# Attention scores on half of the array's rows per head, two query classes at once, and a new split of the PSUM banks

## The edit

A head's queries of two classes (128 of them) are now the stationary operand, on 64 rows of the array; the other head does the same on the other 64 rows. One unit of scores is a class pair: both heads against one run of eight key tiles (1024 keys), in two halves of 512, each into a PSUM bank of its own, so that scores hold banks 4 to 7. The masks, exponentials and transposes still work on four units of 128 rows and seven tiles; a unit is now one head and two classes. From the block v(0, 1) on the projections have two banks in place of three, and the transposes' ring has banks 3 and 2; the weighted sum takes a place in that ring. The steps of TensorE, and the order on ScalarE and VectorE, are moved to fit, and y's and w_out's high and low parts are made at other places in that order. `low_y` and `high_y` go beside the second k block; `low_out(0)` and `low_out(1)` go behind the last scaling. The first two output steps are done by halves of the tokens.

```diff
+        b.bank = b.n % PROJ_RING if b.n < switch else (b.n - switch + (blocks[switch - 1].bank == 0)) % 2
...
+    def in_bank(self, key):
+
+        return 3 if not self.bank(key) else 4 if self.at[key] < self.moved else 2
...
             pair_block("v", j, 1)
+            turn_p(j, 0)
             step("score", j, 1)
-            turn_p(j, 0)
+            turn_p(j, 1)
             pair_block("v", j, 2)
             step("turn_v", j, 1)
-            step("score", j, 2)
-            turn_p(j, 1)
+            step("turn_v", j, 2)
             n = PAIR_BLOCK["g", j, 0].n
             step("part", n, 0)
             step("part", n, 1)
-            step("turn_v", j, 2)
-            step("score", j, 3)
             step("turn_v", j, 3)
             step("part", n, 2)
             step("part", n, 3)
             turn_p(j, 2)
-        step("project", 0)
+        step("project", 0, [0])
+        step("project", 1, [0])
         turn_p(PAIRS - 1, 3)
-        step("project", 1)
+        step("project", 0, [1])
+        step("project", 1, [1])
         step("weigh", PAIRS - 1)
...
                     passes = ((q_hi, keys_hi, True, False), (q_hi, keys_lo, False, False), (q_lo, keys_hi, False, True))
-                    own = OWN_TILES * P
                     for q, keys, first, last in passes:
-                        pe.matmul(front_ps[:, 0:own], q[:, a, :], keys[:, a:a + 3:2, :], start=first, stop=last)
-                    for q, keys, first, last in passes:
-                        pe.matmul(front_ps[:, own:FRONT], q[:, a, :], keys[:, NEAR_TILE:NEAR_TILE + 2, :], start=first, stop=last)
-                        ins_ = pe.matmul(back_ps, q[:, a, :], keys[:, NEAR_TILE + 2:, :], start=first, stop=last)
+                        for half in range(2):
+                            at = RUN_AT[a] + half * RUN // 2
+                            for head in range(2):
+                                r = slice(head * HEAD_DIM, (head + 1) * HEAD_DIM)
+                                ins_ = pe.matmul(score_ps[head][:, half, :], q[r, a, :], keys[r, at:at + RUN // 2, :],
+                                                 start=first, stop=last)
                     ins_.then_inc(scored, 1)
...
+                    for b in range(2):
+                        r, at = slice(b * CQ, (b + 1) * CQ), (FAR_IN_RUN[a] + b) * P
+                        dve.tensor_tensor_reduce(out=p[r, 0:P], in0=seen[r, at:at + P], in1=masks[r, a, 0:P], scale=1.0,
+                                                 scalar=3e38, op0=ALU.add, op1=ALU.min, accum_out=front_min[n % 2][r, :])\
+                            .then_inc(front_masked, 1)
+                    dve.wait_ge(front_masked, 2 * (n + 1))
+                    at = SHARED_IN_RUN[a] * P
+                    dve.tensor_tensor_reduce(out=p[:, P:WIDE], in0=seen[:, at:at + SHARED * P], in1=masks[:, a, P:WIDE], scale=1.0,
+                                             scalar=front_min[n % 2], op0=ALU.add, op1=ALU.min, accum_out=row_min[n % 2]).then_inc(masked, 1)
...
+                    keep_v(j, 0)
                     exponentiate(j, 0)
                     if j:
                         high_attn(j - 1)
-                    keep_v(j, 0)
+                    exponentiate(j, 1)
                     take_v(j, 1)
+                    if j == PAIRS - 1:
+                        high_out(0)
                     keep_back_p(j, 0)
-                    exponentiate(j, 1)
-                    take_v(j, 2)
-                    if j in Y_PAIR:
-                        high_y(Y_PAIR.index(j))
-                    keep_v(j, 1)
                     keep_back_p(j, 1)
                     exponentiate(j, 2)
+                    exponentiate(j, 3)
+                    take_v(j, 2)
+                    keep_v(j, 1)
                     keep_v(j, 2)
```

More of the change, by code:

```diff
@@ L67 @@
 OWN_TILES = 2
+NEAR_TILES = N_KEYS - NEAR_TILE
+PARITIES = 2
+MIDDLE_KEYS, NEAR_KEYS, RUN = (2, 8), 3, 8
+RUN_AT = (0, 3)
+FAR_IN_RUN, SHARED_IN_RUN = (0, 6), (2, 0)
+SHARED = 6
 FRONT_TILES, BACK_TILES = 4, 3
@@ L145, in all_blocks @@
     blocks = [Block(n, t, tb) for n, (t, tb) in enumerate(order)]
+    switch = next(b.n for b in blocks if (b.kind, b.i, b.tb) == ("v", 0, 1))
+    uses = [0] * PROJ_RING
+    for b in blocks:
+        b.bank = b.n % PROJ_RING if b.n < switch else (b.n - switch + (blocks[switch - 1].bank == 0)) % 2
+        b.use = uses[b.bank]
+        uses[b.bank] += 1
     for b in blocks:
@@ L246, in step @@
             self.steps.append(what)
-            if what[0] in ("turn_u", "turn_item", "turn_v", "turn_p_back", "turn_p_front"):
+            if what[0] in ("turn_u", "turn_item", "turn_v", "turn_p_back", "turn_p_front", "weigh"):
                 self.ring.add(what)
+            if what == ("score", 0, 0):
+                self.ring.moved = len(self.ring.at)
         def behind(n):
@@ L387, in build @@
         minus_half = small[:, 0:LT * GROUPS]
-        row_min, row_sum, row_inv, front_min = (small[:, 4 + i:5 + i] for i in range(4))
+        row_min, row_sum, row_inv, front_min = ((small[:, 4 + i:5 + i], stat[:, 0, i:i + 1]) for i in range(4))
         zeros = small[:, 8:12]
@@ L452, in build @@
         proj = [ps[:, r, :] for r in range(PROJ_RING)]
-        turn = [ps[:, 3 + r, :] for r in range(2)]
         ps_dt = ps[:, 5, :]
@@ L460, in build @@
         y_sums = ps[:, 6, BACK:BACK + LT * X_TILES].rearrange("p (c i) -> p c i", c=LT)
-        front_ps, back_ps = ps[:, 5, 0:FRONT], ps[:, 6, 0:BACK]
+        score_ps = [ps[:, 4 + 2 * h:6 + 2 * h, :] for h in range(2)]
         consts_made, rows_loaded, w_row_in = sem("consts_made"), sem("rows_loaded"), sem("w_row_in")
@@ L525, in key_moves @@
         def key_moves(room, bank, tb):
-            near = room[:, NEAR_TILE:, :].rearrange("p t (m e) -> p (t m) e", e=2)
+            near = room[:, NEAR_KEYS:NEAR_KEYS + NEAR_TILES, :].rearrange("p t (m e) -> p (t m) e", e=2)
             if tb == 0:
-                return [(far_tiles(room), bank.rearrange("p (m a b) -> p a b m", a=2, b=2))]
+                classes = bank.rearrange("p (m b a) -> p a b m", a=PARITIES, b=2)
+                far = (RUN_AT[a] + FAR_IN_RUN[a] for a in range(PARITIES))
+                return [(room[:, at:at + 2, :], classes[:, a, :, :]) for a, at in enumerate(far)]
             if tb == 1:
-                return [(room[:, 2:4, 0:MIDDLE], bank[:, 0:2 * MIDDLE].rearrange("p (m c) -> p c m", c=2)),
+                first, last = MIDDLE_KEYS
+                return [(room[:, first:last + 1:last - first, 0:MIDDLE], bank[:, 0:2 * MIDDLE].rearrange("p (m c) -> p c m", c=2)),
                         (near[:, :, 1], bank[:, 2 * MIDDLE:])]
@@ L542, in turn_bank @@
         def turn_bank(key):
-            return turn[RING.bank(key)]
+            return ps[:, RING.in_bank(key), :]
         def by_slot(room, i, half):
@@ L664, in probs_t_free @@
             if j and a == 0:
[L665 to L671, removed]
+                wait_turn(eng, ("weigh", j - 1))
+        out_ps = [[ps[:, 4 + 2 * c + n, :] for n in range(2)] for c in range(LT)]
         with nc.Block() as block:
@@ L1132, in gating @@
                 def gating(j):
-                    dve.wait_ge(weighed, j + 1)
+                    key = ("weigh", j)
+                    wait_turn(dve, key)
                     wait_taken(dve, PAIR_BLOCK["g", j, 0])
-                    dve.scalar_tensor_tensor(
-                        out=view_cols(mix_row(late, KT, j)), in0=weighed_ps.rearrange("p (c i) -> p c i", c=CLASSES), scalar=0.5,
-                        in1=view_cols(gate[:, :]), op0=ALU.mult, op1=ALU.mult).then_inc(gated, 1)
+                    for a in range(PARITIES):
+                        ins_ = dve.scalar_tensor_tensor(
+                            out=view_cols(mix_row(late, KT, j))[:, a, :, :],
+                            in0=turn_bank(key)[:, a * P:(a + 1) * P].rearrange("p (b i) -> p b i", b=2), scalar=0.5,
+                            in1=view_cols(gate[:, :])[:, a, :, :], op0=ALU.mult, op1=ALU.mult)
+                    ins_.then_inc(turn_read[RING.bank(key)], 1)
                 def make_gate(j):
@@ L1156, in low_q @@
                     dve.wait_ge(q_hi_made, j + 1)
[L1157 to L1161, removed]
+                    for a in range(PARITIES):
+                        ins_ = dve.scalar_tensor_tensor(
+                            out=by_class(q_lo[:, :, :])[:, a, :, :], in0=view_cols(proj[b.bank][:, 0:LOC])[:, a, :, :],
+                            scalar=-HEAD_DIM ** -0.5, in1=by_class(q_hi[:, :, :])[:, a, :, :].bitcast(F32), op0=ALU.mult,
+                            op1=ALU.subtract)
                     ins_.then_inc(proj_read[b.bank], 1)
@@ L1204, in _ @@
                             low_k(j, tb)
+                            if tb == 1 and j in Y_PAIR:
+                                low_y(Y_PAIR.index(j))
                         gating(j - 1)
@@ L1208, in _ @@
                         sum_y()
[L1209 to L1219, removed]
```

(106 more changed lines are left out.)

67 lines of the change are left out of this document (28 added, 39 removed).

## The program it belongs to

```python
u = rms_norm(hid, norm_pre_w)
proj = einsum('bsd,de->bse', u, w_in)       # q, k, v, gate: 1024 columns each; z, xbc, dt
# 16 heads of 64; patterns (window, dilation): (128,1), (512,4), (2048,16)
for window, dilation in DILATED_PATTERNS:
    scores = q . k over keys t, t-d, ..., t-window      # softmax per pattern
attn = sum_p softmax(lse)_p * o_p
attn = attn * silu(g_attn)
y = gated_group_rms_norm(mamba2(xbc, dt), z)
out = einsum('bse,ed->bsd', concat(attn, y), w_out)
return hid + rms_norm(out, norm_post_w)
```

## Baseline

| what | value |
| --- | --- |
| median of 3 runs | 832.46 us |
| the profiled execution's time | 833.66 us |
| its span on the slowest core | 831.9 us (cores 824.0 to 831.9) |
| TensorE matmuls busy | 792.1 us, 95% |
| VectorE, ScalarE, GpSimd busy | 405.4, 357.7, 192.7 us |
| chain that ended last | TensorE 88%, VectorE 5% |
| mask and minimum, 128x512 (L1109) | 690 ns each |
| exponential, 128x896 (L1483) | 1046 ns each |
| high part of a weight tile, ScalarE (L1252) | 1049 ns each |
| low part of a weight tile, GpSimd (L772) | 2459 ns each |

### One profiled run, no edit

How to read it: one execution, slowest core, us unless ns; L and a number is a source line. 1 busy time by engine, 2 the same in 40 slices (tenths; PEclk the granted TensorE clock), 3 DMA queues, 4 the chain that set the end, 5 groups by cost and what they waited for, 6 DMA issues and landing times.

```text
span 831.9 us, 11978 instructions; the slowest of 8 cores (824.0 to 831.9 us)
## 1 busy us (share of the span) xinstructions
PE 792.1 (95%) x4767; PEld 680.8 (82%) x4767; DVE 405.4 (49%) x673; ACT 357.7 (43%) x704; POOL 192.7 (23%) x139
## 2 busy tenths in 40 slices
PE   2789999999999999999999999998999999999897
PEld 2567787888888888888898888988888898989785
DVE  4586586556656656565342332415234241413554
ACT  5656453356356355464442433424243242513442
POOL 3583022203213123123322113231211222121001
PEclk9999999999999999999999999999999999999999
DMA  8421020101101101102352311111111111116901
GB/s 232 152 84 45 1 76 26 52 1 51 52 0 52 51 1 51 26 26 54 127 36 74 100 41 51 52 51 28 49 42 36 52 52 51 29 48 187 292 3 50
DMA packets 68750, 51.69 MB, mean 62 GB/s; under 512 B 4252, under 2 KB 63320, under 8 KB 68440
## 3 DMA queue, kind: packets, MB, share of 16 engines
q1 hardware_dynamic: 68520, 49.88, 21.1%
q0 software_dynamic: 176, 1.05, 1.2%
HBM read 48.83 MB, written 2.10 MB: 61 GB/s over the span
## 4 chain that ended last, share of the span: by engine, by line
PE 88%; DVE 5%; SPq 2%; issue 2%; ACT 1%; POOL 1%; DMA 1%; DVEq 0%; POOLq 0%; ACTq 0%
PE ps L1617 20%; PE ps L1619 20%; PE ps L1618 20%; PE ps L1801 3%; PE ps L1655 3%; PE ps L1638 2%; PE ps L1819 2%; DVE conv_out L897 2%; PE ps L1775 2%; PE ps L1844 2%; PE ps L1845 2%; PE ps L1846 2%; PE ps L1729 1%; PE ps L1772 1%; SPq L679 1%
## 5 line engine op out<-in xcount | busy, mean ns | idle before, releaser
L1617 PE MATMUL ps<-u_hi,w_hi 128*128 128x512 f32 (+3 forms) x928 | 339.7, 366 | 1.1 <-POOL w_lo L772 1.1
L1619 PE MATMUL ps<-u_hi,w_lo 128*128 128x512 f32 (+3 forms) x928 | 330.2, 356 | 0.0
L1618 PE MATMUL ps<-u_lo,w_hi 128*128 128x512 f32 (+3 forms) x928 | 329.2, 355 | 0.0
L772 POOL TENSOR_TENSOR w_lo<-w_raw,w_hi 128x1024 fp32r<-128x1024 f32 x50 | 123.0, 2459 | 518.7 <-ACT w_hi L1252 518.7
L1619 PEld LDWEIGHTS ps<-u_hi,w_lo 128*128 128x128 f32 x928 | 175.8, 189 | 23.7
L1617 PEld LDWEIGHTS ps<-u_hi,w_hi 128*128 128x128 f32 x928 | 176.6, 190 | 22.3 <-issue 1.3
L1618 PEld LDWEIGHTS ps<-u_lo,w_hi 128*128 128x128 f32 x928 | 176.5, 190 | 20.7
L897 DVE SCALAR_TENSOR_TENSOR conv_out<-conv_in,taps,conv_out 128x512 f32<-128x512 f32 (+1 forms) x132 | 119.9, 909 | 15.6 <-ACT conv_out L1293 12.3
L1305 ACT ACTIVATE tanh<-conv_out 128x512 f32<-128x512 f32 (+1 forms) x44 | 26.4, 599 | 95.4 <-DVE conv_out L897 95.4
L1109 DVE CUSTOM_DVE_ANT_0 probs<-ps,front_masks 128x512 f32<-128x512 f32 x32 | 22.1, 690 | 80.4 <-PE ps L1775 80.4
L1150 DVE TENSOR_TENSOR keys_lo<-ps,keys_hi 128x320 fp32r<-128x320 f32 (+2 forms) x32 | 15.8, 516 | 85.7 <-ACT keys_hi L1425 85.7
(11 more groups left out here) (206 smaller groups left out, 1015.3 us busy)
## 6 DMA issues: line engine op xcount, KB each, us to landing
w_raw<-in_w_in SPq DMA_DIRECT2D x52, 512.0 KB, 3.8
late<-in_w_out SPq DMA_DIRECT2D x16, 512.0 KB, 9.3
x_tok<-in_x SPq DMA_DIRECT2D x14, 512.0 KB, 8.1
x_tok_last<-in_x SPq DMA_DIRECT2D x2, 512.0 KB, 7.4
front_masks<-in_masks SPq DMA_DIRECT2D x1, 1024.0 KB, 4.7
y_d<-y POOLq DMA_DIRECT2D x1, 1024.0 KB, 14.9
late<-y_d SPq DMA_DIRECT2D x1, 1024.0 KB, 8.0
x_res<-in_x SPq DMA_DIRECT2D x1, 1024.0 KB, 12.9
```

Source lines behind the costliest of these rows:

```text
L772: pool.tensor_tensor(w_lo[t % LOW_RING][:, :, :], w_raw[t % LOW_RING][:, :, :], w_hi[t % HIGH_RING][:, :, :].bitcast(F32), ALU.subtract).t ...
L1617: pe.matmul(dst, hi[:, kk, :], u_of[kk], start=(kk == 0), stop=False)
L1618: pe.matmul(dst, hi[:, kk, :], u_of[KT + kk], start=False, stop=False)
L1619: last = pe.matmul(dst, lo[:, kk, :], u_of[kk], start=False, stop=(kk == KT - 1))
```

## Timing with the edit

Faster: a run takes 1.4% less time than it did.

The changed kernel takes 820.65 us against 832.33 us before, a ratio of 0.986 (95% interval 0.984 to 0.988): 11.7 us faster. The profiled execution has a span of 818.7 us on core 6, and 816.9 to 818.7 us over the cores (before: 824.0 to 831.9). Four runs stand behind the 820.65 us, three of 820.4 to 820.8 and one of 840.3: in a few executions here the cores of a die showed a lower clock and took longer, and where such a run would distort a median (two of the experiments), the undisturbed times are given and called so.

The account below looks back on a forecast made before the run. The prediction took TensorE, busy 95% of the span, as the bound. From 832.5 us it took 18 for scores and 2 at the end, and added 4 of waits: 816 us, range 809 to 823.

Parts of the forecast that it names:

- 0.88 for faster: Whole kernel: the chance given that the changed kernel is faster than before; slower had 0.08.
- 0.04 for same: Whole kernel: the chance given that the time stays the same as before.
- halves of the rows overlap as halves of the columns seem to: Score matmuls: two heads on different rows and banks run side by side; otherwise 5.5 us a pair and 838 us in all.
- The size of it: Scores: a pair of heads falls from 5.0 us to 12 x 0.23 = 2.8 us, 18 us less over eight pairs.
- The wait in each pair: TensorE waits for ScalarE's copy that frees a transpose bank, at 8 against 7.5 us: 0.5 us per pair, 4 in all.
- TensorE's waits were small: Kernel before: TensorE busy 95% of the span and hardly waiting from 440 us on, so its own steps set the time.
- The end: First output step: it waited 2.2 us before; its operands are ready earlier, so about 2 us more go.
- Two projection banks in place of three: Projections: two banks should be enough, since a block lasts longer than its copies; no time added.

## Afterwards

### Why the prediction was right in its direction and range, and where its steps missed

The forecast was 816 us with 809 to 823 as the range; measured were 820.65 us, 11.7 us less than the 832.33 us before. The main cause of the gain is that the score matmuls of two heads, each on 64 of the array's 128 rows, run side by side. With both heads' matmuls on the same 64 rows, and their number, size, order and banks kept, the kernel took 841.7 us: the overlap is worth 21 us, and without it the change would have been a loss of 9 us. Against the kernel before, the scores became 15.5 us shorter, but 10.2 us of that were given back inside the pairs, and other parts of the change added to it. The forecast's sum came out 5 us too low only because larger errors partly cancelled, which is luck. Its chances did not fit its own range either: if faster means by more than 2%, that is below 815.8 us, the forecast of 816 stood at the border and most of the range above it, and 0.88 for faster against 0.04 for same was far too sure. The gain is 1.4%.

- **Do halves of the rows overlap as halves of the columns seem to?** Yes. The inference from the weighted sums (0.115 us for an instruction that streams 256 columns through half of the array's columns, as long as 128 columns of a transpose) held: 12 matmuls of 512 columns pass in 1.60 us, and in 3.00 us when they share their rows. The Trainium skill, "TensorEngine Tiling (Array Packing)", section "Key Properties", states that tiles operate independently; the trace agrees, with 0.47 us for four matmuls on two halves against 0.93 us on one.
- **The size of it.** Twelve times 0.23 us, 2.8 us a pair, was the forecast; 3.19 us were measured, against 5.13 us before. That is 1.94 us a pair, 15.5 us in all, not 18. The term left out the cost of going over from the full array to halves of its rows and back. With 15 of the units cut in two a pair took 47.72 us in place of 46.97, which is 0.37 us for each additional visit. The same page and section of the Trainium skill state that a change of tiling mode drains TensorE; the trace agrees in so far as it has a cost at both ends of a visit, with the first two matmuls taking 0.33 us in place of 0.24 and the full array's transposes coming 0.32 us after the last two.
- **The wait in each pair.** The forecast had 0.5 us a pair, 4 us in all, for a copy that frees a transpose bank behind two exponentials on ScalarE. No pair but the first waited for that bank. The wait that came stands at the transposes of v: 0.83 us of idle time, and 1.06 us a pair from start to start. The new order puts these transposes right behind the block that they turn, and ScalarE begins the copy of that block only behind the second exponential: the block's last matmul ended by 571.66 us, the copy began at 572.23, the transposes at 572.71. With these transposes half a gate block later the kernel took 813.3 to 813.6 us. So the forecast had the late queue right and the step that meets it wrong: it counted back from the bank, and did not ask of each step of TensorE where its newest operand is made. Another 0.2 us a pair went to steps beside the units of scores. Together 10.2 us were given back in eight pairs, where 4 were forecast.
- **A wait not foreseen.** In the first pair TensorE waits up to 4.0 us for a transpose bank (by core: 0 to 4.0 us), and on the three cores with the longest waits it ran at the lower clock for a while after. ScalarE frees the bank behind a weight's high part, and that weight lands 13 us after its issue, where the median transfer takes 4.3 us. The late landing is not new: in the kernel before one weight of this stretch took 12.2 us on core 6, and no wait of TensorE came of it; the new order on ScalarE made it one. With the copy put first the wait was gone on every core and the kernel took 818.65 us. The three cores that begin their pairs last waited 0 to 1.0 us and still ended at 817.1 to 818.4 us, so the wait cost the slowest core some 2 us and not 4.
- **A gain not in the sum.** y's high and low parts stood between the scores of two pairs and made those 2.4 us longer than the others, 50.04 us against 47.64. That stood in the trace before, as 2.4 us of waits of the scores for VectorE and 2.0 us of waits for a transpose bank, both in these two pairs; the forecast used only that TensorE's waits were small, and its sum has no term for y. Moving y's parts alone, in the kernel before, gave 826.8 us in place of 832.3, 4.8 us of it in these two periods.
- **The end.** 2 us were forecast, for a wait of 2.2 us ahead of the first output step. The stretch from the seventh weighted sum to the eighth went from 42.42 to 38.26 us on core 6; 0.67 us of that is what every pair gains, so 3.5 us are the end's. The wait went, and with it the lower clock behind it: output matmuls came 0.43 us apart until 780 us, where the ordinary distance is 0.23. On the three cores that had the same wait and kept the full clock before (0, 2 and 3), this stretch took 40.8 us, so there the end gained about 1.9 us, as forecast.

The ledger of core 6, from its first scores to its eighth weighted sum (368.6 us before, 360.5 after), against the forecast:

| part | forecast, us | core 6, us |
| --- | --- | --- |
| scores of eight pairs | -18 | -15.5 |
| given back inside the eight pairs | +4 | +10.2 |
| y's parts between the scores of two pairs | no term | -4.8 |
| first pair: 3.8 of wait, 1.7 of slow clock | no term | +5.5 |
| the end | -2 | -3.5 |
| sum | -16 | -8.1 |

The slowest core's time fell by more than that, 11.7 us, because the wait of the first pair falls on the cores that begin early: cores 0, 2 and 7, which begin last in the kernel after and had at most 1.0 us of it, need 11.0 to 12.4 us less from their first scores to their end. When a core begins its scores, 409.4 to 415.9 us before and 409.7 to 414.8 after, varies from core to core in both kernels; that core 6 began 4.9 us earlier after the change lies within that spread. Two projection banks in place of three made no wait that a trace shows, as forecast.

### What to carry to other kernels

When a contraction is only 64 deep, two such matmuls on the two halves of the rows, into different banks, cost one; count the number of visits to that mode and not only the matmuls, since each visit cost some 0.37 us beside a unit of 1.6 us. When steps are put in a new order, go through them and ask of each one where its newest operand or its free bank comes from, and what stands ahead of that copy in its engine's queue; here two such places gave back 1.06 us a pair and up to 4 us once. And if a few periods of a repeated stage are longer than the rest, as two of 50.0 us among 47.6 us here, look there first: it is time to be had without touching the main work.

### What the runs showed of the hardware that was not expected

- TensorE started matmuls of one half of the rows ahead of matmuls of the other half that stand earlier in the program. With head 0's six listed ahead of head 1's six, head 1 began 0.59 us after head 0 (519.88 and 519.29 us), while three of head 0's had not begun; the unit took 2.19 us, not the 3.0 us of a strict sequence.
- A wait can cost more than its length. After 2.2 us of wait (the kernel before, at the first output step, core 6) matmuls came 0.43 us apart in place of 0.23, and after 3.8 us (the changed kernel, first pair, core 6) the mean granted clock was 0.60 over 4 us: part of each stretch was at the lower level, 1.2 GHz. This cost about 1.6 us, beside a wait of 2.2 or of 3.8. It is not certain to follow: three of the eight cores had the same 2.2 us and kept the full clock (1.00 on core 2 from 774 to 778 us, 0.57 on core 7), and with v's transposes put later a core waited 3.3 us and its clock stayed at 1.00.
- The transfer of one weight tile took 13.1 us on core 6 of the changed kernel, against a median of 4.3 us. From 425 to 436 us its queue moved 0.30 MB, 27 GB/s, and in the two us after that 243 and 288 GB/s. A transfer of 9.6 to 14.9 us stands at this place in the kernel before too, on every core. What held them up was not tried; a write of y from GpSimd's queue had been issued 17 us before.
